# Gated mixer outputs with time along the partitions, an earlier split of slab four, and an earlier norm of head 2

## The diff under test

The two products in `outputs` change operands: the result has the time along the partitions, 128 tokens to a column block of the bank, and the product with the state takes the 64 queries of a chunk as weights and the 128 columns of the state as moving data, writing 64 partitions. The squares of a head are then summed along the free axis by VectorE (`head_reduced`), ScalarE takes the root of its result, VectorE multiplies the outputs by the reciprocal (`head_normed`), and TensorE turns the normed tile back with four transposes (`head_turned`). `head_sums` and `head_spread` are gone. The split of slab number 3 (the fourth) moves forward in the programs of ScalarE and VectorE. Root and norm of head 2 move to the first half of step n = 6.

```diff
@@ -282,7 +282,8 @@
     row_max, row_weights, attn_hi = sem("softmax_max"), sem("softmax_weights"), sem("attn_hi")
     gla_scan, gla_exps, gla_decayed = sem("gla_differences"), sem("gla_exps"), sem("gla_decayed")
     gla_states, gla_keys = sem("gla_states"), sem("gla_keys")
-    gla_squared, gla_rstd, gla_diag, gla_gated = sem("gla_squared"), sem("gla_rstd"), sem("gla_diag"), sem("gla_gated")
+    gla_squared, gla_summed, gla_rstd = sem("gla_squared"), sem("gla_squares_summed"), sem("gla_rstd")
+    gla_normed, gla_gated = sem("gla_normed"), sem("gla_gated")
     gla_hi, gla_lo = sem("gla_hi"), sem("gla_lo")
     silu_done, hid_in, hid_hi_done, hid_lo_done = sem("silu_done"), sem("hid_in"), sem("hid_hi_done"), sem("hid_lo_done")
     p_hi_done, ple_sigmoid, x_done = sem("p_hi_done"), sem("ple_sigmoid"), sem("x_done")
@@ -760,25 +761,24 @@
             T.wait_ge(gla_states, n + 1)
             T.wait_ge(gla_decayed, n + 1)
             qb = decay[n]
+
             for j in range(TT):
-                T.matmul(ps[:, chunk[j]], v_hg[:, j, hd * P:(hd + 1) * P], a_t[:, chunk[j]],
+                T.matmul(ps[:, chunk[j]], a_t[:, chunk[j]], v_hg[:, j, hd * P:(hd + 1) * P],
                          start=not back and j == 0, stop=False, skip_group_check=True)
             for c in range(NCH):
                 if c != (NCH - 1 if back else 0):
-                    sl = slice(c * HG_CHUNK, (c + 1) * HG_CHUNK)
-                    ins = T.matmul(ps[:, sl], st[:, c, :], qb[:, sl], start=False, stop=True, skip_group_check=True)
+                    rws = slice(HG_CHUNK * (c % 2), HG_CHUNK * (c % 2 + 1))
+                    ins = T.matmul(ps[rws, chunk[c // 2]], qb[:, c * HG_CHUNK:(c + 1) * HG_CHUNK], st[:, c, :], start=False,
+                                   stop=True, skip_group_check=True)
             passed(("gla_out", n), ins)
             tile["gla_o", hd].done = state["whole"]
 
-        def head_sums(hd, b):
-            T.wait_ge(gla_squared, hd + 1)
-            ps = take(("gla_sum", hd), b)
-            whole(("gla_sum", hd), sum_rows(ps[:, 0:TT], zt[:, 8 + hd, :], True, True))
-
-        def head_spread(hd, b):
-            T.wait_ge(gla_diag, hd + 1)
-            ps = take(("gla_row", hd), b)
-            whole(("gla_row", hd), T.matmul(ps[:, :], ones, zt[:, 8 + hd, :], start=True, stop=True))
+        def head_turned(hd, b):
+            T.wait_ge(gla_normed, hd + 1)
+            ps = take(("gla_t", hd), b)
+            for j in range(TT):
+                ins = T.transpose(ps[:, chunk[j]], zt[:, 4 + hd, chunk[j]], ident)
+            whole(("gla_t", hd), ins)
 
         piece(MIX - 1, 0, 0)
         piece(MIX - 1, 0, 1)
@@ -797,8 +797,6 @@
             attend(unit)
             unit += 1
             state_updates(n)
-            if n >= 2 and n % 2 == 0:
-                head_sums(n // 2 - 1, 7)
             piece(g, 1, 0)
             if n in VALUES_ODD:
                 values(VALUES_ODD[n])
@@ -812,7 +810,7 @@
             unit += 1
             outputs(n)
             if n >= 2 and n % 2 == 0:
-                head_spread(n // 2 - 1, 3)
+                head_turned(n // 2 - 1, 3)
 
 
         hv, lv = ([w[g % RING][:, :].rearrange("p (k c) -> p k c", k=HEADS) for g in (WO + 2, WO + 3)] for w in (w_hi, w_lo))
@@ -834,10 +832,9 @@
 
         gated_rows(0, 0, 3)
         gated_rows(1, 0, 3)
-        head_sums(3, 6)
         gated_rows(2, 0, 3)
         gated_rows(3, 0, 3)
-        head_spread(3, 5)
+        head_turned(3, 5)
         gated_rows(4, 0, 3)
         gated_rows(5, 0, 3)
         for f in range(6):
@@ -1227,6 +1224,8 @@
             V.wait_ge(vector_step, step(V.scalar_tensor_tensor(angle, turns, -c, angle, ALU.mult, ALU.add)))
         V.tensor_scalar(angle, angle, -PI, PI, ALU.max, ALU.min).then_inc(angles_done, 1)
 
+        split(3)
+
 
         t = tile["cols"]
         V.wait_ge(psum_ready, t.done)
@@ -1256,7 +1255,6 @@
         copied(("c", 3), c_raw[:, 3, :])
         for j in range(2):
             sum_tiles(tmp[2 * j:2 * j + 2], lora_squared, 2 * j, 0, 2, lora_summed)
-        split(3)
         t = tile["x_row"]
         V.wait_ge(psum_ready, t.done)
         V.tensor_copy(xrow[:, :], t.ps[:, :]).then_inc(t.free, 1)
@@ -1442,18 +1440,24 @@
                     V.wait_ge(vector_step, step(ins))
             ins.then_inc(gla_states, 1)
 
-        def head_sums(hd):
+        def head_normed(hd):
             r = rcol[:, TT * hd:TT * (hd + 1)]
-            rstd(r, ("gla_sum", hd))
-            diagonal(zt[:, 8 + hd, :], r, gla_diag)
+            V.wait_ge(gla_rstd, hd + 1)
+            V.wait_ge(vector_step, step(V.reciprocal(r, r)))
+            o = per_tile(zt[:, 4 + hd, :])
+            V.tensor_tensor(o, o, r.unsqueeze(2).broadcast_to([P, TT, P]), ALU.mult).then_inc(gla_normed, 1)
+
+        def head_reduced(hd):
+            V.wait_ge(gla_squared, hd + 1)
+            V.reduce_sum(rcol[:, TT * hd:TT * (hd + 1)], per_tile(zt[:, 8 + hd, :]), AX.X).then_inc(gla_summed, 1)
 
         def head_scaled(hd):
-            ps, o = tile["gla_row", hd], zt[:, 4 + hd, :]
+            ps, o = tile["gla_t", hd], zt[:, 4 + hd, :]
             V.wait_ge(psum_ready, ps.done)
-            V.scalar_tensor_tensor(o, o, col("g_hgo", hd), ps.ps[:, :], ALU.mult, ALU.mult).then_inc(ps.free, 1)
+            V.tensor_scalar(o, ps.ps[:, :], col("g_hgo", hd), None, ALU.mult).then_inc(ps.free, 1)
 
         def head_gated(hd):
-            ps, o = tile["gla_row", hd], zt[:, 4 + hd, :]
+            ps, o = tile["gla_t", hd], zt[:, 4 + hd, :]
             V.wait_ge(ps.free, ps.value)
             V.wait_ge(z_act, gate_ready[hd])
             V.tensor_tensor(o, o, zt[:, 16 + hd, :], ALU.mult).then_inc(gla_gated, 1)
@@ -1495,12 +1499,18 @@
             if n >= 3 and n % 2:
                 head_scaled(n // 2 - 1)
             split(MIX + n + 1)
+            if n == 6:
+                head_reduced(2)
             if n >= 6:
                 state_updates(n)
+            if n == 6:
+                head_normed(2)
             if n >= 5:
                 head_gated(n - 5)
             unit += 1
             weights_max(unit)
+            if n in (2, 4):
+                head_reduced(n // 2 - 1)
             if n < 2 * HEADS - 1:
                 decayed_queries(n + 1)
             weights(unit)
@@ -1512,8 +1522,8 @@
             if n < 6:
                 state_updates(n)
             out_of_psum(2 * n)
-            if n >= 2 and n % 2 == 0:
-                head_sums(n // 2 - 1)
+            if n in (2, 4):
+                head_normed(n // 2 - 1)
             unit += 1
             if n < 4:
                 weights_max(unit)
@@ -1531,8 +1541,9 @@
         copied(("gla_o", 3), zt[:, 7, :])
         added(("wo", WO + 1, 2), xT[:, 6, :])
         added(("wo", WO + 1, 3), xT[:, 7, :])
+        head_reduced(3)
         split(WO + 3)
-        head_sums(3)
+        head_normed(3)
         split(FF)
         head_scaled(3)
         head_gated(3)
@@ -2175,7 +2186,9 @@
             A.activation(zt[:, 8 + hd, :], zt[:, 4 + hd, :], ACT.Square).then_inc(gla_squared, 1)
 
         def head_root(hd):
-            root(("gla_sum", hd), rcol[:, TT * hd:TT * (hd + 1)], tile["gla_sum", hd].ps[:, 0:TT], P)
+            r = rcol[:, TT * hd:TT * (hd + 1)]
+            A.wait_ge(gla_summed, hd + 1)
+            A.activation(r, r, ACT.Sqrt, bias=eps_col, scale=1.0 / P).then_inc(gla_rstd, 1)
 
         def head_output(hd):
             A.wait_ge(gla_gated, hd + 1)
@@ -2213,6 +2226,7 @@
             if n == 6:
                 in_place(18, ACT.Silu)
                 in_place(19, ACT.Silu)
+                head_root(2)
             if n < 2 * HEADS - 1:
                 gate_keys(n + 1)
                 decays(n + 1)
```

## The program it belongs to

```python
def gla_chunkwise(q, k, v, logf):          # per head: S=512, DK=DV=128, chunks of 64
    ...
    A = jnp.einsum('bhntd,bhnsd->bhnts', q_intra, k_intra) * mask
    o_intra = jnp.einsum('bhnts,bhnsv->bhntv', A, v)
    ...
    o_inter = jnp.einsum('bhntd,bhndv->bhntv', q * jnp.exp(b), s_before)
    return (o_intra + o_inter).reshape(B, H, S, DV)

def hgrn2(hq, hf_fwd, hf_bwd, hi, hg, lb, g_out):
    ...
    o = (o_f + o_b).transpose(0, 2, 1, 3)
    o = rms_norm(o, g_out).reshape(B, S, HG_WIDTH)
    return (o * jax.nn.silu(hg.astype(jnp.float32))).astype(hq.dtype)
```

## Baseline

| what | value |
|---|---|
| time, median of 3 runs | 1613.77 us (1613.70 to 1614.22) |
| the profiled execution: its own time | 1614.11 us |
| the profiled execution: span | 1612.8 us |
| PE (TensorE matmul) busy | 1597.4 us, 99% of the span |
| DVE (VectorE) busy | 892.8 us, 55% |
| ACT (ScalarE) busy | 659.8 us, 41% |
| DMA over the span | 144.25 MB, mean 89 GB/s |
| chain that ended last, by engine | PE 97%, DVE 1%, ACT 1% |
| granted TensorE clock | 0.999 of full speed |

### Profiler output for the unedited kernel

The page is one execution under the profiler, slowest core; times in us unless marked ns, Lnnn a source line. Parts: engine busy times, 40 slices in busy tenths (PEclk is TensorE's granted clock), DMA queues, the critical chain, the costliest instruction groups (busy, mean ns, idle before and its releaser), DMA issues.

```text
span 1612.8 us, 17935 instructions
## 1 busy us (share of the span) xinstructions
PE 1597.4 (99%) x7464; PEld 1307.1 (81%) x7464; DVE 892.8 (55%) x1203; ACT 659.8 (41%) x805; POOL 11.7 (1%) x25
## 2 busy tenths in 40 slices
PE   8999999999999999999999999999999999999998
PEld 7777677888888888888898888888887888888887
DVE  6776657664444432258636644354445887776323
ACT  5657666442223221155433333233335444343212
POOL 2000000000000000000000000000000000000000
PEclk9999999999999999999999999999999999999999
DMA  6221011132333233223321222322223223233222
GB/s 195 72 79 53 27 53 53 53 105 85 111 105 97 87 105 103 81 98 105 105 85 55 77 91 99 105 78 89 94 79 105 89 95 104 79 105 106 90 104 78
DMA packets 119343, 144.25 MB, mean 89 GB/s; under 512 B 6097, under 2 KB 106288, under 8 KB 119264
## 3 DMA queue, kind: packets, MB, share of 16 engines
q1 hardware_dynamic: 118032, 139.96, 26.4%
q0 software_dynamic: 1232, 3.16, 0.6%
HBM read 141.01 MB, written 2.10 MB: 89 GB/s over the span
## 4 chain that ended last, share of the span: by engine, by line
PE 97%; DVE 1%; ACT 1%; issue 0%; DMA 0%; SPq 0%; ACTq 0%; DVEq 0%
PE bank L398 28%; PE bank L400 28%; PE bank L399 28%; PE bank L946 1%; PE bank L706 1%; PE bank L724 1%; PE bank L705 1%; PE bank L769 1%; PE bank L929 1%; PE bank L465 1%; PE bank L1048 1%; PE bank L764 1%; PE bank L752 1%; PE bank L1050 0%; PE bank L715 0%; PE bank L733 0%
## 5 line engine op out<-in xcount | busy, mean ns | idle before, releaser
L1123 DVE TENSOR_TENSOR slab_lo<-slab_raw,slab_hi 128x2048 fp32r<-128x2048 f32 (+2 forms) x128 | 291.5, 2278 | 322.2 <-ACT slab_hi L1965 321.7
L398 PE MATMUL bank<-h_hi,slab_hi 128*128 128x512 f32 x1160 | 460.2, 397 | 2.0 <-DVE slab_lo L1123 2.0
L400 PE MATMUL bank<-h_hi,slab_lo 128*128 128x512 f32 x1160 | 452.6, 390 | 0.0
L399 PE MATMUL bank<-h_lo,slab_hi 128*128 128x512 f32 x1160 | 452.2, 390 | 0.0
L1965 ACT ACTIVATE slab_hi<-slab_raw 128x2048 fp32r<-128x2048 f32 (+1 forms) x127 | 240.7, 1897 | 172.6 <-DMA slab_raw<-in_w_down 141.3
L398 PEld LDWEIGHTS bank<-h_hi,slab_hi 128*128 128x128 f32 x1160 | 218.1, 188 | 50.9 <-issue 4.4
L399 PEld LDWEIGHTS bank<-h_lo,slab_hi 128*128 128x128 f32 x1160 | 218.2, 188 | 46.4 <-issue 2.2
L400 PEld LDWEIGHTS bank<-h_hi,slab_lo 128*128 128x128 f32 x1160 | 218.0, 188 | 46.0
L1165 DVE TENSOR_TENSOR tmp<-bank,x_rstd_rows 128x512 f32<-128x512 f32 x98 | 66.5, 687 | 95.2 <-PE bank L400 95.1
L398 PE MATMUL bank<-slab_hi,h_hi 128*128 128x256 f32 (+1 forms) x224 | 74.8, 334 | 0.0
L400 PE MATMUL bank<-slab_hi,h_lo 128*128 128x256 f32 (+1 forms) x224 | 73.6, 329 | 0.0
(11 more groups left out here) (438 smaller groups left out, 2244.9 us busy)
## 6 DMA issues: line engine op xcount, KB each, us to landing
slab_raw<-in_w_in SPq DMA_DIRECT2D x39, 1024.0 KB, 4.9
slab_raw<-in_w_up SPq DMA_DIRECT2D x33, 1024.0 KB, 5.0
slab_raw<-in_w_down SPq DMA_DIRECT2D x22, 1024.0 KB, 4.9
slab_raw<-in_w_gate SPq DMA_DIRECT2D x11, 1024.0 KB, 5.1
slab_raw<-in_w_o SPq DMA_DIRECT2D x4, 1024.0 KB, 5.0
slab_raw<-in_w_ple_gate SPq DMA_DIRECT2D x4, 1024.0 KB, 4.8
slab_raw<-in_w_ret_o SPq DMA_DIRECT2D x4, 1024.0 KB, 5.2
slab_raw<-in_w_sgu_o SPq DMA_DIRECT2D x4, 1024.0 KB, 4.7
```

Of the source, the lines that this page charges most:

```text
L398: T.matmul(ps, a_hi, b_hi, start=start, stop=False, skip_group_check=skip)
L399: T.matmul(ps, a_hi, b_lo, start=False, stop=False, skip_group_check=skip)
L400: return T.matmul(ps, a_lo, b_hi, start=False, stop=stop, skip_group_check=skip)
L1123: V.tensor_tensor(w_lo[j][:, 0:n], raw[j][:, 0:n], w_hi[j][:, 0:n].bitcast(F32), ALU.subtract).then_inc(slab_lo, 1)
```

## Measured

The kernel needs nearly the same time, 0.33% less.

The changed kernel takes 1608.83 us (median of 7 runs, 1608.21 to 1609.64), the kernel before in the same comparison 1614.02 us. The ratio is 0.9967 with a 95% interval of 0.9958 to 0.9976: 5.2 us faster. That is the direction that was forecast, 3.5 us short of it, and 0.3 us above the upper end of the range.

What follows compares the result with a forecast made beforehand. TensorE was taken to bound the kernel, busy 1597.4 of 1612.8 us. From 1613.8 us, 2.0 (split), 5.5 (norm) and 1.0 (state products) were subtracted, giving 1605.3 us, between 1601.0 and 1608.5 us 8 times in 10.

Steps and rivals of the forecast that it cites:

- What is taken from its queue shortens the time almost one to one.: Whole kernel: TensorE, busy 1597.4 of 1612.8 us, sets the time, so work removed from its queue comes off almost fully.
- The earlier norm of head 2 removes no TensorE wait that I can see.: Step n = 6: moving root and norm of head 2 earlier was given no saving in the sum.
- The rival of the prediction: VectorE waits for ScalarE's squares, softmax weights come late, TensorE waits 12 us over three heads: 1617.3 us; slower 0.03.
- The split: Before slab 3: VectorE's low part, moved ahead of the parameter columns, ends TensorE's 1.95 us wait; about 2.0 us less.
- The norm: Outputs of four heads: spread (3.7 us) and sums (3.6) go, four transposes each (1.8 in all) come; net 5.5 less.
- The state products: Products with the state, 14 records in 1.51 us: overlapping halves would save 3.6 us over 112 records; 1.0 was taken.

## Afterwards

### Why the prediction was right in direction and too low in time

**The outcome.** The kernel became 5.2 us faster (1614.02 to 1608.83). It did not gain more because of one new wait of TensorE, which is the main cause of the miss. By the traces TensorE's queue became about 10 us shorter: 2.0 from the earlier split, about 2.8 from the exchanged operands, and 4 x (0.9 + 0.43) = 5.3 from the norm. Of that 2.3 us went into the new wait, for the gated keys that VectorE writes before the last head's backward scores, and 1.65 us into work at half clock behind it. With VectorE's order in that step alone changed, so that the gated keys come before two residual additions and the low part of a gated output, the kernel took 1604.97 us, with the wait and the half clock both gone. What is left is 6.1 us: by the timelines the changed kernel is 333.43 - 327.32 = 6.1 us ahead once the mixer's gated products are done. At the residual, at 689.56 us, it waits 0.3 us and is 5.66 us ahead, and its span is 5.6 us shorter.

**"What is taken from its queue shortens the time almost one to one."** This is the step that failed: about 10 us were taken from TensorE's queue, and 5.2 came off the time. The prediction said itself that work on VectorE costs where TensorE then waits for it, but its sum had no term for a wait. It named slack only for what the earlier split pushes back and for the last head's norm, and there it was right: no new wait of TensorE stands at either. The chain on ScalarE and VectorE to the gated keys of n = 7, the backward direction of the last head, was not looked at. It had 0.39 us: keys at 293.34 us, TensorE there at 293.73. Two things used that up. TensorE's own work in that step shrank from 18.03 to 16.16 us, which is the saving itself, and with the old chain would have left a wait of 17.64 - 16.16, about 1.5 us. And the chain grew from 17.64 to 18.49 us, 0.85 more: the early root put a table load of 1.28 us and a root of 0.30 ahead of ScalarE's decay exponents, and VectorE's reciprocal and diagonal, 0.81 us, no longer stand just before the keys. Together: 18.49 - 16.16 = 2.33, and the trace has 2.31 (2.47 from start to start). The first of the two is enough to use up the slack: with the operands alone exchanged in the kernel before, the keys took 17.69 us and were ready just as TensorE came.

**"The earlier norm of head 2 removes no TensorE wait that I can see."** Wrong too. With the norm of head 2 back at its old place alone the waits were 2.03 us, 1.27 of them at the transposes, and the kernel took 1606.85 us; so the early norm does spare the transposes a wait. What it costs at the keys is little: the chain to them took 18.29 us with the late norm and 18.49 with the early one, as the late one puts a reduction, a reciprocal and a product of VectorE into it. The Trainium skill (ScalarE: Activation LUTs, "What ACT_TABLE_LOAD costs") gives a load 1283 ns and each switch a further drain of about 1380 ns. The trace agrees with the load, 1.28 us, and shows no such drain here: the activation before ends at 277.75 us, the load starts at 277.77, and the root behind it at 279.07.

**The rival of the prediction** had VectorE wait for the squares, delay the softmax weights and make TensorE wait 4 us in each of three heads. There is no such wait: behind the softmax weights the trace has 0.3 us once, at 260.81 us. The wait that came was of the same kind, order on VectorE, in another place and a fifth as large.

**The half clock** was in no term. Behind 2.3 us of idle time the granted clock was 0.76, 0.50 and 0.89 in the three stretches of 2 us from 288 us on, and it cost about 1.65 us. In the profiled executions of the two kernels with the norm back or the keys first, the clock there stayed at 1.00. When such a fall comes is not shown as a rule: two waits of 1.27 and 0.76 us brought none here, and every profile of this case has one beside two waits of 1.0 and 1.2 us between 1228 and 1241 us; in the kernel before the clock was 0.58 and 0.56 in the two stretches from 1240 to 1244 us.

**The split, 2.0 us forecast.** Right. The wait of 1.95 us is gone, and the split moved alone gave 1612.50 against 1614.84 us, 1.9 by the ratio.

**The norm, 5.5 us forecast.** Right, by the traces; no run changed the norm alone. In the steps the transposes take 0.49 us (0.44 forecast) for a spread of 0.92, and the sums of 0.9 us are gone. At the last head it is 0.35 us for 0.46, but the product behind the old spread took 0.64 us to the next start where the one behind the transposes takes 0.32, and the sums there took 0.81 us. That is 5.3 us in all.

**The state products, 1.0 us forecast.** The forecast was that 14 records of 0.108 us, with half the weights and twice the moving columns, might gain little. Too small: that the two halves might overlap was named, and its size was hedged. 64-column weights on alternating halves took 1.02 us for 14 records, 0.073 each, against 0.108, and the exchange alone gave 2.6 us by the runs. The state updates of the kernel before, at 0.076 a record, were the right price all along. What they did not show is that the products just ahead take 0.08 us more. The Trainium skill (TensorEngine Tiling, "When to Use Tiling") names this very move, to swap the stationary and the streaming operand where the streaming one has 64 columns and to tile the columns in two. The Trainium skill (TensorEngine Tiling, "Theoretical Speedup") gives up to 2x for a dimension of 64; the trace has 1.5x. The Trainium skill (TensorEngine Tiling, "Key Properties") says that a switch of tiling mode drains TensorE. The trace has 0.08 us more in the group ahead of such a switch; whether that is the drain no run here shows.

So the sum forecast 8.5 us, the queue gave about 10, and 4 were lost again at one wait. The two errors had opposite signs, and the second was larger; that they partly cancelled is luck, and brought the forecast nearer than its steps were.

### What to carry to other kernels

When TensorE sets the time and its work in a step gets shorter, look in that step for the chain on the other engines that ends last before TensorE's next demand, and compare its slack with what is taken away: here 0.4 us against 1.9. The view of the waits of the kernel before shows no such place, as a wait of zero and a slack of 0.4 look alike; only the two timelines side by side do. And before moving work to an earlier place on ScalarE, ask which chain its table load will land in. Then ask whether work that no engine waits for stands ahead of what is wanted: with the gated keys put ahead of two residual additions and a low part, and nothing removed, the kernel took 1604.97 us for 1608.83, 3.9 us less.

### What the runs showed of the hardware

- A wait of 2.31 us was followed, from 1.3 us after its end, by about 3.4 us at the lower of the two clock levels (1.2 of 2.4 GHz), though TensorE was busy again at once; the lost clock (1.65 us) cost nearly as much as the wait. Two waits of 1.0 and 1.2 us, near 1238 us in the kernel before, were also followed by such a fall.
- Products with 64 columns of weights, written to alternating halves of one PSUM bank's partitions, started 0.073 us apart, with 128 moving columns each; with 128 columns of weights and 64 moving ones it was 0.108.
- Executions of one kernel differ in mean clock, and the time follows it only in part. With the norm of head 2 at its old place they took 1605.6 and 1605.7 us at 0.999, and 1608.0 and 1608.4 us at 0.998. But the changed kernel took 1608.21 us at 0.996 and 1608.46 at 0.998, and with the keys first it took 1604.87 us at 0.997 and 1605.08 at 0.999.
